# The constants of the first block, fetched later and used two strips later

## The chip, the cores and the metric

The kernel runs on one core of a Trainium2 chip. The metric is the time of one execution in microseconds (us) of device time, the median of several runs. The engines that matter are TensorE (PE, whose weight loads the profile lists apart as PEld), VectorE (DVE), ScalarE (ACT), GpSimd (POOL), and SyncE (SP), which here only issues the loads of weights.

## The reference

Two transformer blocks follow each other on 256 tokens of width 1024, in fp32. The change touches the start of the first:

```
h = rmsnorm(x, ln1_g)
qa, ka, va, qb, kb, vb, ga, gb = split(h @ w_in)            # w_in: 1024 x 5120
qa, ka, qb, kb = rope(rmsnorm per head of 64, gain), angles = positions * inv_freq
oa = dilated_attention(qa, ka, va)   # strides 1, 4, 16, banded masks
ob = banded_attention(qb, kb, vb, sinks)
mix = sigmoid(ga) * (oa @ w_branch_a) + sigmoid(gb) * (ob @ w_branch_b)
x = x + mix @ w_out;  x = x + relu(rmsnorm(x) @ w_up)^2 @ w_down
```

The second block has two layers with rope of its own, and differential attention whose factor is lam = exp(sum) − exp(sum) + init for each layer. Cosines and sines of both blocks, the masks and the lambdas are made once, early in the first block.

## The kernel before

Each engine has its own queue, written out by hand, and the queues meet at semaphores. Nothing is reordered: an instruction that waits holds back all that stands behind it on its engine.

A product in fp32 is made of three matmuls: weights and activations are split into a high part and the rest, and high by high, high by low and low by high are summed. A unit of weights is 1 MB (`raw`). SP loads it into one of five slots, once PE has used the unit that was there (`used`). ACT writes its high half (`split_hi`, whi, L493, four instructions), DVE then its low half (`split_lo`, wlo, L500, four instructions), and PE waits for the low half (`lo_done`).

The first projection goes by strips of 512 columns, two units each. Strip s takes PE 48 matmuls of 512 columns. Strips 0 to 6 are the loop `for s in range(S1_SOLID)` on ACT and on DVE. In its step s ACT reads the finished strip s − 1 out of PSUM (`read_proj1`, L653; it waits for PE's end of that strip) and splits units 2s + 2 and 2s + 3, that is strip s + 1; DVE follows with the low halves of the same units. So the step of the loop is one ahead of the strip whose weights it makes; "strip s + 1" below is always the strip that PE multiplies.

Between the splits stand the small works:

- POOL: memsets, the fetches of ten constants (positions, gains, sinks, lambda vectors), the factors of the first norm (`rms_pool`, L551 and L553; `rms_rstd` releases ACT's first read), half of them for the gates (`hrs`), and the causal parts of the masks behind `mask_mod`.
- DVE: `angles` (which waits for all ten fetches and for POOL's constants), `stride_masks`, `lambdas_sums`, later `lambdas` (waits for ACT's exponentials), `sum_squares` and `norm_heads` of the heads, token tile by token tile. The inverse root between these two is POOL's (L551, L553, a power).
- ACT: sines, cosines and the lambdas' exponentials behind `ang_ready` and `lam_sum`, with two loads of activation tables; `head_square` (L843), the squares of the heads' norms.

Behind strip 6 the first attention begins, in steps of one unit i. PE computes `scores(i)` only when DVE has written the negated row maximum of unit i − 1 (`top_ready`, ntop, L1065), and between the units it fills in matmuls of the gates' strips (`gate_piece`). DVE makes the maximum in `maxima`, which stands behind the third `norm_heads`.

Of the kernel before, what the change touches and what calls it, by code (L numbers as in the profile page):

```python
# [8 lines left out]
P = 128  # L9
# [143 lines left out]
ALU = mybir.AluOpType  # L153
# [4 lines left out]
def build(nc, x, positions, ln1_g, w_in, q_norm_a, k_norm_a, q_norm_b, k_norm_b, sinks, w_branch_a,  # L158
# [19 lines left out]
    with ctx:  # L178
# [71 lines left out]
        mask = little("mask", [P, 6, TOK], BF16)  # L250
        ident = little("ident", [P, P])
        dist = little("dist", [P, P], I32)
# [4 lines left out]
        inv = little("inv", [P, ROPES])  # L257
# [302 lines left out]
        def rms_pool(pool, i):  # L560
            for t in range(TT):
                pool.wait_ge(rms_sum, 2 * i + t + 1)
                rsqrt(pool, lrs[:, t:t + 1], mv[:, t, 1:2], 1.0 / DM, EPS1, rms_rstd)

        @block.gpsimd
        def _(pool):
            pool.memset(ident[:, :], 0.0)
            pool.drain()
            pool.affine_select(out=ident[:, :], in_=ident[:, :], compare_op=ALU.not_equal, fill=1.0,
                               base=0, pattern=[[-1, P]], channel_multiplier=1).then_inc(ident_ready, 1)  # L570
            pool.memset(half[:, :], -0.5)
            pool.memset(one_lam[:, :, :], 1.0)
            pool.wait_ge(hi_done, 2)
            with nc.allow_non_contiguous_dma(reason="positions, one to a partition"):
                pool.dma_start(pos_i[:, 0, :], positions.rearrange("a (t p) -> p (a t)", p=P)).then_inc(const_loaded, 16)
                pool.dma_start(pos_i[:, 1, :], positions_2.rearrange("a (t p) -> p (a t)", p=P)).then_inc(const_loaded, 16)
            for j, g in enumerate((q_norm_a, k_norm_a, q_norm_b, k_norm_b)):
                pool.dma_start(gain[:, j, :], g[0, :].partition_broadcast(P)).then_inc(const_loaded, 16)
            pool.dma_start(sink1[:, :], sinks[0, :].partition_broadcast(P)).then_inc(const_loaded, 16)
            pool.dma_start(sink2[:, :, :], swa_sink_2.partition_broadcast(P)).then_inc(const_loaded, 16)  # L580
            pool.dma_start(subg[:, :, :], diff_subln_g_2.partition_broadcast(P)).then_inc(const_loaded, 16)
            pool.dma_start(dlam[:, :, :, :], diff_lambda_2.partition_broadcast(P)).then_inc(const_loaded, 16)
            for j, f in enumerate(INV_FREQ):
                pool.memset(inv[:, j:j + 1], f)
            pool.memset(mask[:, :, :], 0.0)

            pool.iota(dist[:, :], [[1, P]], base=P, channel_multiplier=-1).then_inc(consts_set, 1)
            pool.drain()
            rms_pool(pool, 0)
            pool.drain()  # L590
            pool.tensor_scalar(hrs[:, :], lrs[:, :], 0.5, None, ALU.mult).then_inc(half_rstd, 1)
            pool.wait_ge(mask_mod, 1)
            for kind in range(5):
                pool.affine_select(out=mask[:, kind, P:TOK], in_=mask[:, kind, P:TOK], compare_op=ALU.is_ge,
                                   fill=NEG, base=0, pattern=[[-1, P]], channel_multiplier=1)
            for kind, least in ((0, 0), (5, 0), (3, 1)):
                pool.affine_select(out=mask[:, kind, 0:P], in_=mask[:, kind, 0:P], compare_op=ALU.is_ge,
                                   fill=NEG, base=-least, pattern=[[1, P]], channel_multiplier=-1)
            pool.drain().then_inc(mask_pool, 1)
            for i, (heads, _) in enumerate(NORMS):  # L600
                pool.wait_ge(head_ss, i + 1)
                rsqrt(pool, rstd[:, 0:heads], ssum[:, 0:heads], 1.0 / HD, EPS1, head_rstd)
            for s in range(S1_GATES, S1):
                pool.wait_ge(proj_out, 2 * s + 2)
                g = gates[:, :, (s - S1_GATES) * BW:(s - S1_GATES + 1) * BW]
                pool.tensor_scalar(g, g, 0.5, 0.5, ALU.mult, ALU.add).then_inc(gate_half, 1)
            rms_pool(pool, 1)
            for l in range(LAYERS):
                q = 3 * l
                norm_pool(pool, q)  # L610

                for j in range(HALF):
                    pool.wait_ge(o_act, UNITS * l + HALF + j + 1)
                    rsqrt(pool, drs[:, j:j + 1], dss[:, j:j + 1], 1.0 / (2 * HD), EPS2, drs_ready)
                norm_pool(pool, q + 1)
                norm_pool(pool, q + 2)
# [286 lines left out]
        def _(act):  # L903
# [9 lines left out]
            for s in range(S1_SOLID):  # L913
                if s == 1:
                    split_hi(act, 2 * s + 2)
                    read_proj1(act, s - 1)
                else:
                    if s > 0:
                        read_proj1(act, s - 1)
                    split_hi(act, 2 * s + 2)  # L920
                split_hi(act, 2 * s + 3)
                if s == 0:
                    rms_act(act, 0, (1,))
                if s == 2:
                    act.wait_ge(ang_ready, 1)
                    act.activation(sinb[:, :, :], ang[:, :, :], ACT.Sin)
                    act.activation(cosb[:, :, :], part[:, :, :], ACT.Sin).then_inc(trig_ready, 1)
                    act.wait_ge(lam_sum, 1)
                    act.activation(dexp[:, :, :], dsum[:, :, :], ACT.Exp).then_inc(lam_exp, 1)
                if s in (3, 4):  # L930
                    head_square(act, s - 3)
                if s == 6:
                    head_square(act, 2)
# [444 lines left out]
        def lambdas(dve):  # L1378
            dve.wait_ge(lam_exp, 1)
            for l, init in enumerate(LAMBDA_INIT):  # L1380
                dve.scalar_tensor_tensor(lam[:, l:l + 1], dexp[:, l, 0:1], init, dexp[:, l, 1:2], ALU.add, ALU.subtract)
                dve.tensor_scalar(subg[:, l, :], subg[:, l, :], 1.0 - init, None, ALU.mult)
            dve.drain()
            dve.tensor_copy(one_lam[:, :, 1:2], lam[:, :].unsqueeze(2))

        @block.vector
        def _(dve):
# [10 lines left out]
            for s in range(S1_SOLID):  # L1398
                for j in range(2):
                    split_lo(dve, 2 * s + 2 + j)  # L1400
                if s == 0:
                    angles(dve)
                    stride_masks(dve)
                    lambdas_sums(dve)
                if s == 3:
                    lambdas(dve)
                    sum_squares(dve, 0)
                if s == 4:
                    norm_heads(dve, 0)
                    sum_squares(dve, 1)  # L1410
                if s == 5:
                    norm_heads(dve, 1)
# [748 lines left out]
```

## Time and profile before

| | |
|---|---|
| time, median of 3 runs | 1322.57 us (1321.15 to 1324.18) |
| span of the profiled execution | 1321.2 us (no time beside the span is recorded for it) |
| PE busy | 1306.3 us, 99% |
| DVE busy | 925.2 us, 70% |
| ACT busy | 640.9 us, 49% |
| POOL busy | 70.0 us, 5% |
| mean granted clock of PE | 0.997 |

The busy shares are means over stages with different limits. Within the first 100 us DVE and ACT are at times as full as PE, so what a small work costs is read there from the idle time in front of the next instruction that waits, and from what released it.

### The profile page before, as it was taken

Reading aid. Unit: us, or ns where it says so; the run is one execution under the profiler, and the core shown is the slowest. Engines: PE = TensorE matmul, PEld = TensorE weight load, DVE = VectorE, ACT = ScalarE, POOL = GpSimd, SP = SyncE. Lnnn points to the kernel's source line nnn. Section 1 sums busy time; section 2 is a strip of 40 time slices with the busy share of each in tenths; the row PEclk is TensorE's granted clock in tenths of the full one; section 3 lists DMA queues with packets and bytes.
Section 4 is the critical chain, followed back from the end, with each engine's and each line's share of the span. In section 5 each row is a group of like instructions: output and inputs, shape, how many; then the busy total and the mean of one; then the engine's idle time right before and its main releaser. Section 6 shows DMA issues by size and latency. Waiting matters only on the chain.

```text
span 1321.2 us, 17217 instructions
## 1 busy us (share of the span) xinstructions
PE 1306.3 (99%) x6973; PEld 1102.8 (83%) x6973; DVE 925.2 (70%) x1188; ACT 640.9 (49%) x839; POOL 70.0 (5%) x145
## 2 busy tenths in 40 slices
PE   8999999999999999999999999999999999999997
PEld 7887788888888888887888888888888877888886
DVE  6698777766656666788876666776666888676665
ACT  6777635443335444457554444444443566544441
POOL 4121000000000000000300000000000003000000
PEclk9999999999999999999999999999999999999999
DMA  8543565555555555653565555465555444655550
GB/s 303 192 159 87 138 238 166 190 193 190 194 208 199 191 191 191 191 145 100 171 223 191 192 191 190 154 236 193 187 193 186 160 128 127 231 190 192 188 188 33
DMA packets 155167, 238.11 MB, mean 180 GB/s; under 512 B 4248, under 2 KB 110768, under 8 KB 155088
## 3 DMA queue, kind: packets, MB, share of 16 engines
q1 hardware_dynamic: 154704, 236.47, 54.7%
q8 instruction: 55, 0.90, 0.3%
q0 software_dynamic: 384, 0.54, 0.2%
q14 instruction: 24, 0.20, 0.0%
HBM read 235.95 MB, written 1.05 MB: 179 GB/s over the span
## 4 chain that ended last, share of the span: by engine, by line
issue 86%; PE 10%; POOL 2%; POOLq 1%; ACT 1%; DMA 0%; DVE 0%; SPq 0%; DVEq 0%; ACTq 0%
PE ps L1561 2%; PE ps L1563 2%; PE ps L1562 2%; POOLq L552 1%; POOL drs L553 1%; PE ps L1705 1%; PE ps L1628 1%; POOL lrs L553 1%; PE ps L1714 0%; DMA raw<-in_w_in_dram 0%; PE ps L1729 0%; ACT ebuf L734 0%; PE ps L1683 0%; PE ps L1603 0%; PE ps L1604 0%
## 5 line engine op out<-in xcount | busy, mean ns | idle before, releaser
L527 DVE TENSOR_TENSOR wlo<-raw,whi 128x2048 fp32r<-128x2048 f32 x172 | 391.8, 2287 | 129.2 <-ACT whi L519 129.2
L519 ACT ACTIVATE whi<-raw 128x2048 fp32r<-128x2048 f32 x197 | 369.8, 1905 | 22.3 <-DMA raw<-in_w_up_dram 11.1
L1924 PE MATMUL ps<-xt_both,whi 128*128 128x512 f32 x1504 | 358.7, 390 | 0.0
L1924 PEld LDWEIGHTS ps<-xt_both,whi 128*128 128x128 f32 x1504 | 279.1, 188 | 55.9
L1929 PEld LDWEIGHTS ps<-xt_both,wlo 128*128 128x128 f32 x1504 | 193.4, 191 | 7.6
L1241 DVE TENSOR_REDUCE hid_a<-ps 128x512 f32<-128x1024 f32 (+1 forms) x98 | 115.3, 1177 | 119.5 <-PE ps L1929 119.3
L1929 PE MATMUL ps<-xt_both,wlo 128*128 128x256 f32 x1504 | 195.7, 283 | 0.0
L1561 PE MATMUL ps<-whi,ht_hi 128*128 128x512 f32 x480 | 187.7, 391 | 0.0
L1562 PE MATMUL ps<-wlo,ht_hi 128*128 128x512 f32 x480 | 187.3, 390 | 0.0
L1563 PE MATMUL ps<-whi,ht_lo 128*128 128x512 f32 x480 | 186.8, 389 | 0.0
L877 ACT ACTIVATE hid_b<-hid_a 128x512 f32<-128x512 f32 x40 | 25.2, 631 | 236.5 <-DVE hid_a L1241 236.5
L1561 PE MATMUL ps<-whi,xt_both 128*128 128x512 f32 (+1 forms) x288 | 112.8, 392 | 0.0
L1562 PE MATMUL ps<-wlo,xt_both 128*128 128x512 f32 (+1 forms) x288 | 109.0, 378 | 0.0
L1563 PE MATMUL ps<-whi,xt_both 128*128 128x512 f32 (+1 forms) x288 | 109.0, 378 | 0.0
L1563 PEld LDWEIGHTS ps<-whi,ht_lo 128*128 128x128 f32 x480 | 90.1, 188 | 19.1
L1561 PEld LDWEIGHTS ps<-whi,ht_hi 128*128 128x128 f32 x480 | 90.3, 188 | 17.4
L1562 PEld LDWEIGHTS ps<-wlo,ht_hi 128*128 128x128 f32 x480 | 90.3, 188 | 16.8
L892 ACT ACTIVATE ht_hi<-hid_b 128x512 fp32r<-128x512 f32 x36 | 22.8, 633 | 94.1 <-DVE hid_b L1264 94.1
L500 DVE SCALAR_TENSOR_TENSOR wlo<-raw,g_cols,whi 128x512 fp32r<-128x512 f32 x80 | 56.1, 767 | 13.9 <-ACT whi L493 13.9
L1561 PEld LDWEIGHTS ps<-whi,xt_both 128*128 128x128 f32 x288 | 54.2, 188 | 12.0 <-issue 2.7
L1563 PEld LDWEIGHTS ps<-whi,xt_both 128*128 128x128 f32 x288 | 54.2, 188 | 10.4
L1562 PEld LDWEIGHTS ps<-wlo,xt_both 128*128 128x128 f32 x288 | 54.3, 189 | 8.6
(233 smaller groups left out, 1340.6 us busy)
## 6 DMA issues: line engine op xcount, KB each, us to landing
raw<-in_ffn_w_in_dram SPq DMA_DIRECT2D x80, 1024.0 KB
raw<-in_ffn_w_out_dram SPq DMA_DIRECT2D x44, 1024.0 KB
raw<-in_w_in_dram SPq DMA_DIRECT2D x36, 1024.0 KB
raw<-in_w_up_dram SPq DMA_DIRECT2D x16, 1024.0 KB
raw<-in_w_down_dram SPq DMA_DIRECT2D x16, 1024.0 KB
raw<-in_w_out_dram SPq DMA_DIRECT2D x8, 1024.0 KB
raw<-in_ffn_w_in_dram SPq DMA_DIRECT2D x16, 512.0 KB
raw<-in_w_out_dram SPq DMA_DIRECT2D x8, 512.0 KB
```

The source lines that it names most:

```text
L500: m = dve.scalar_tensor_tensor(wlo[j][:, cols], raw[j][:, cols], g_cols[:, k:k + 1], whi[j][:, cols].bitcast(F32), ALU.mult, ALU.subtract)
L519: act.activation(whi[j][:, :], raw[j][:, :], ACT.Copy).then_inc(hi_done, 1)
L527: dve.tensor_tensor(wlo[j][:, :], raw[j][:, :], whi[j][:, :].bitcast(F32), ALU.subtract).then_inc(lo_done, 1)
L553: pool.tensor_tensor(dst, dst, half[:, 0:dst.shape[-1]], ALU.pow).then_inc(done, 1)
L877: act.activation(hid_b[:, 0, :], hid_a[:, 0, :], ACT.Silu).then_inc(hid_act, 2)
L892: act.activation(ht_hi[s % 2][:, 0:2, :], hidden2, ACT.Copy).then_inc(ht_hi_done, 2)
L1241: return dve.tensor_reduce(hid_a[:, j, k * TOK:(k + n) * TOK].rearrange("p (k n) -> p k n", k=n), ps[:, b:b + n, :].rearrange("p k (j n) - ...
L1561: pe.matmul(o, hi[:, k, tok], block_of(whi, u, b, width), start=start, stop=False)
L1562: pe.matmul(o, hi[:, k, tok], block_of(wlo, u, b, width), start=False, stop=False)
L1563: return pe.matmul(o, lo[:, k, tok], block_of(whi, u, b, width), start=False, stop=stop)
L1924: pe.matmul(o(k).rearrange("p (j n) -> p j n", j=2), whi[w][:, block(b, k)], xt_both[:, :, b, :], start=b == 0, stop=False)
L1929: m = pe.matmul(o(k)[:, 0:TOK], wlo[w][:, block(b, k)], xt_hi[:, b, :], start=False, stop=b == KD - 1)
```

## The change

Three moves; no work is added or dropped.

```
             pool.memset(one_lam[:, :, :], 1.0)
-            pool.wait_ge(hi_done, 2)
+            for j, f in enumerate(INV_FREQ):
+                pool.memset(inv[:, j:j + 1], f)
+            pool.memset(mask[:, :, :], 0.0)
+            pool.iota(dist[:, :], [[1, P]], base=P, channel_multiplier=-1).then_inc(consts_set, 1)
+            pool.drain()
+            rms_pool(pool, 0)
+            pool.drain()
+            pool.tensor_scalar(hrs[:, :], lrs[:, :], 0.5, None, ALU.mult).then_inc(half_rstd, 1)
             with nc.allow_non_contiguous_dma(reason="positions, one to a partition"):
...
             pool.dma_start(dlam[:, :, :, :], diff_lambda_2.partition_broadcast(P)).then_inc(const_loaded, 16)
-            for j, f in enumerate(INV_FREQ):
-                pool.memset(inv[:, j:j + 1], f)
-            pool.memset(mask[:, :, :], 0.0)
-            pool.iota(dist[:, :], [[1, P]], base=P, channel_multiplier=-1).then_inc(consts_set, 1)
-            pool.drain()
-            rms_pool(pool, 0)
-            pool.drain()
-            pool.tensor_scalar(hrs[:, :], lrs[:, :], 0.5, None, ALU.mult).then_inc(half_rstd, 1)
             pool.wait_ge(mask_mod, 1)
...
-                if s == 2:
+                if s == 3:
                     act.wait_ge(ang_ready, 1)
                     act.activation(sinb[:, :, :], ang[:, :, :], ACT.Sin)
...
-                if s == 0:
+                if s == 2:
                     angles(dve)
                     stride_masks(dve)
                     lambdas_sums(dve)
                 if s == 3:
-                    lambdas(dve)
                     sum_squares(dve, 0)
                 if s == 4:
+                    lambdas(dve)
                     norm_heads(dve, 0)
                     sum_squares(dve, 1)
```

On POOL the fetches, which waited for the high halves of units 0 and 1, now stand behind `hrs`; what stood behind them goes ahead of them. On DVE the block of angles, masks and sums moves from behind the low halves of step 0 (units 2 and 3, strip 1) to behind those of step 2 (units 6 and 7, strip 3).

On ACT, around steps 2 and 3 of the loop (whi is the high half of a unit, square the heads' squares, proj the read of a strip), before:

```order
L926 ACT_TABLE_LOAD
L926 ACTIVATE sinb<-ang 128x80
L927 ACTIVATE cosb<-part 128x80
L929 ACT_TABLE_LOAD
L929 ACTIVATE dexp<-dsum 128x4
L653 ACTIVATE proj_80<-ps,lrs 128x64 x4
L653 ACTIVATE proj_80<-ps,lrs 128x256
L653 ACTIVATE proj_80<-ps,lrs 128x64 x4
L653 ACTIVATE proj_80<-ps,lrs 128x256
L493 ACTIVATE whi_66<-raw_52,g_cols 128x512 x4
L493 ACTIVATE whi_67<-raw_53,g_cols 128x512 x4
L843 ACTIVATE square_87<-proj_80 128x1536
```

Of the change, from the same two high halves on (line numbers are one lower there):

```order
L493 ACTIVATE whi_66<-raw_52,g_cols 128x512 x4
L493 ACTIVATE whi_67<-raw_53,g_cols 128x512 x4
L925 ACT_TABLE_LOAD
L925 ACTIVATE sinb<-ang 128x80
L926 ACTIVATE cosb<-part 128x80
L928 ACT_TABLE_LOAD
L928 ACTIVATE dexp<-dsum 128x4
L842 ACTIVATE square_87<-proj_80 128x1536
L652 ACTIVATE proj_80<-ps,lrs 128x512 x2
```

The sines and the exponential stood ahead of the read of strip 2, and now stand between the high halves of strip 4 and the first square.

On DVE, from the second unit of step 3 to the first head norm (wlo is the low half of a unit, lam and subg are the lambdas' work, ssum the sum of squares, L1198 begins `norm_heads`), before:

```order
L500 SCALAR_TENSOR_TENSOR wlo_60<-raw_53,g_cols,whi_67 128x512 x4
L1381 SCALAR_TENSOR_TENSOR lam<-dexp 128x1
L1382 TENSOR_SCALAR subg<-subg 128x128
L1381 SCALAR_TENSOR_TENSOR lam<-dexp 128x1
L1382 TENSOR_SCALAR subg<-subg 128x128
L1384 COPY one_lam<-lam 128x2
L1189 TENSOR_REDUCE ssum<-square_87 128x24
L500 SCALAR_TENSOR_TENSOR wlo_56<-raw_49,g_cols,whi_63 128x512 x4
L500 SCALAR_TENSOR_TENSOR wlo_57<-raw_50,g_cols,whi_64 128x512 x4
L1198 TENSOR_TENSOR proj_80<-proj_80,rstd 128x1536
```

Of the change:

```order
L500 SCALAR_TENSOR_TENSOR wlo_60<-raw_53,g_cols,whi_67 128x512 x4
L1188 TENSOR_REDUCE ssum<-square_87 128x24
L500 SCALAR_TENSOR_TENSOR wlo_56<-raw_49,g_cols,whi_63 128x512 x4
L500 SCALAR_TENSOR_TENSOR wlo_57<-raw_50,g_cols,whi_64 128x512 x4
L1380 SCALAR_TENSOR_TENSOR lam<-dexp 128x1
L1381 TENSOR_SCALAR subg<-subg 128x128
L1380 SCALAR_TENSOR_TENSOR lam<-dexp 128x1
L1381 TENSOR_SCALAR subg<-subg 128x128
L1383 COPY one_lam<-lam 128x2
L1197 TENSOR_TENSOR proj_80<-proj_80,rstd 128x1536
```

The five instructions of the lambdas moved from ahead of the sum of squares to behind the low halves of strip 5, directly ahead of the first head norm. The orders of PE and SP are the same in both kernels.

## Rows read from the trace of the kernel before

**Rows 1.** The page: span, and busy time of PE.

```profile
span 1321.2 us, 17217 instructions
...
PE 1306.3 (99%) x6973; PEld 1102.8 (83%) x6973; DVE 925.2 (70%) x1188; ACT 640.9 (49%) x839; POOL 70.0 (5%) x145
```

**Rows 2.** Windows, one strip: length; busy of PE, PEld, DVE, ACT, POOL; clock, DMA.

```profile
66.40:77.30 10.90, 10.90 (x49) 9.01 (x48) 10.66 (x17) 6.47 (x12) 5.08 (x2) 1.00 0.59 192
```

**Rows 3.** Timeline of ACT: start, us, instruction, [idle before, released by].

```profile
26.15 2.48 ACT L653 ACTIVATE proj<-ps,lrs 128x256 f32<-128x256 f32 x10 [0.28 <-POOL lrs L553]
...
40.17 1.28 ACT L926 ACT_TABLE_LOAD   x1
...
44.87 2.48 ACT L653 ACTIVATE proj<-ps,lrs 128x64 f32<-128x64 f32 x10 [1.45 <-PE ps L1563]
...
52.31 1.49 ACT L843 ACTIVATE square<-proj 128x1536 f32<-128x1536 f32 x1
55.75 1.27 ACT L653 ACTIVATE proj<-ps,lrs 128x512 f32<-128x512 f32 x2 [1.94 <-PE ps L1563]
56.90 5.01 ACT L493 ACTIVATE whi<-raw,g_cols 128x512 fp32r<-128x512 f32 x8
```

**Rows 4.** Timeline of DVE, 25 to 96 us.

```profile
25.27 0.17 DVE L1344 CAST pos_f<-pos_i 128x4 f32<-128x4 int32 x1
...
30.30 5.58 DVE L500 SCALAR_TENSOR_TENSOR wlo<-raw,g_cols,whi 128x512 fp32r<-128x512 f32 x8
...
49.82 5.39 DVE L500 SCALAR_TENSOR_TENSOR wlo<-raw,g_cols,whi 128x512 fp32r<-128x512 f32 x8 [6.70 <-ACT whi L493]
55.13 0.15 DVE L1381 SCALAR_TENSOR_TENSOR lam<-dexp 128x1 f32<-128x1 f32 x1
...
55.78 1.75 DVE L1189 TENSOR_REDUCE ssum<-square 128x24 f32<-128x1536 f32 x1
59.49 5.39 DVE L500 SCALAR_TENSOR_TENSOR wlo<-raw,g_cols,whi 128x512 fp32r<-128x512 f32 x8 [1.97 <-ACT whi L493]
64.80 1.75 DVE L1198 TENSOR_TENSOR proj<-proj,rstd 128x1536 f32<-128x1536 f32 x1
...
71.90 5.38 DVE L500 SCALAR_TENSOR_TENSOR wlo<-raw,g_cols,whi 128x512 fp32r<-128x512 f32 x8
...
88.12 0.81 DVE L1189 TENSOR_REDUCE ssum<-square 128x10 f32<-128x640 f32 x1
...
92.11 0.83 DVE L1198 TENSOR_TENSOR proj<-proj,rstd 128x640 f32<-128x640 f32 x1 [1.85 <-POOL rstd L553]
...
95.69 0.15 DVE L1065 TENSOR_SCALAR ntop<-top 128x1 f32<-128x1 f32 x1
```

**Rows 5.** POOL's first fetch, and the last of the ten, us to landing.

```profile
13.41 0.94 POOL L575 DMA_DIRECT2D pos_i<-in_positions_dram  x1 [11.79 <-ACT whi L493]
...
dlam<-in_diff_lambda_dram POOLq DMA_DIRECT2D x1, 256.0 KB, 3.9
```

**Rows 6.** Timeline of PE's weight loads (PEld), 22 to 152 us.

```profile
22.75 0.19 PEld L1561 LDWEIGHTS ps<-whi,xt_both 128*128 128x128 f32 x1 [0.41 <-DVE wlo L500]
...
96.02 0.52 PEld L1705 LDWEIGHTS ps<-qkt 64*128 64x128 f32 x6 [0.35 <-DVE ntop L1065]
...
151.40 0.42 PEld L1714 LDWEIGHTS ps<-ident,ebuf 128*128 128x128 f32 x4 [1.23 <-DVE ebuf L1091]
```

**Rows 7.** PE's first strip, and windows: length, PE busy, granted clock, DMA share, GB/s.

```profile
8.99 3.73 PE L1628 MATMUL ps<-whi,xt_both 128*128 128x512 f32 x8 [1.98 <-ACT whi L493]
...
9.00:10.00 1.00, 1.00 (x3) 0.56 1.06 414
10.00:12.00 2.00, 2.00 (x6) 0.50 1.03 409
12.00:13.00 1.00, 1.00 (x4) 0.73 1.04 389
...
142.00:152.00 10.00, 9.00 (x68) 1.00 0.51 157
```

## The prediction

> **What bounds the kernel now.** I read the page first. TensorE (PE) is busy for 1306.3 of 1321.2 us [rows 1], so an edit on another engine moves the time only if it makes PE wait, or ends a wait of PE. Next I read the stretch that the change touches. Every strip of the first projection is 48 matmuls, and the matmuls of the strips follow each other without a gap: from 66.40 to 77.30 us PE is busy for all 10.90 us, and VectorE (DVE) for 10.66 of the same 10.90 [rows 2]. Both engines are full there; only PE is the bound, since DVE works one to two strips ahead.
>
> Then the timelines of ScalarE (ACT) and DVE, for their idle time (in brackets behind a row). The block of sines on ACT runs from 40.17 to 44.87 − 1.45 = 43.42 us, and behind it ACT had to wait 1.45 us for PE anyway [rows 3]. The angles, masks and lambda sums on DVE run from 25.27 to 30.30, when DVE goes on with strip 2. DVE then idles 6.70 us before 49.82, for ACT's high halves, and 1.97 us before 59.49, for the same reason [rows 4]. From 59.49 to 88.93 no row of DVE's shown has such idle time: what DVE is late by at 64.80 it is still late by at 88.12.
>
> Last, PE's loads, to see where it next needs DVE [rows 6]. Strip 6 begins where the window of [rows 2] ends, at 77.3; of DVE's low halves for it, eight in 5.38 us from 71.90, the four that PE needs first are ready at 74.59 [rows 4], 2.7 us early. The tight place is the second step of the first attention. PE may not compute the scores of unit 1 before DVE has written the negated maximum of unit 0 (ntop, 95.69 + 0.15 = 95.84 us) [rows 4]. PE loads for these scores at 96.02, and the profile names exactly this release [rows 6]. Here DVE is 0.18 us ahead, no more.
>
> **The change, part by part.**
>
> *POOL.* Ahead of the factors only memsets and the iota are left, on an idle engine. The factors can come earlier: ACT waited 0.28 us for them at 26.15 [rows 3]. ACT can win that much, but its later reads wait for the end of a strip on PE, as at 44.87, and lose it again. The only wait of PE's in that region, 0.41 us at 22.75, is for DVE's low halves [rows 6], which this edit doesn't touch. So the gain lies between 0 and 0.41 us; I take 0. The ten fetches, each at no more than the 0.94 us of the first, issue within 9.4 us behind the factors, which were there when ACT read them at 26.15, so by 35.6; the last and largest then lands 3.9 us later [rows 5], by 39.5. Their first reader, DVE's angles, now stands behind the low halves of strip 3, at 49.82 − 6.70 = 43.12 us. Nothing waits; the cover is 3.6 us at the worst.
>
> *DVE's 5.03 us block (25.27 to 30.30)* goes into the 6.70 us hole before 49.82, with 1.67 us to spare [rows 4]. Taking it out of its old place makes the low halves of strip 2 earlier, where PE did not wait for them: gain 0. Its releases come at about 46.3 (angles), 47.3 (masks) and 48.2 us (sums). POOL's mask work then runs beside the low halves at 49.82. In its old place it ran beside those of 30.30, which took 5.58 us against 5.39 [rows 4]: 0.2 us at most, and DVE waits behind them anyway.
>
> *ACT's sines* come behind both high halves of strip 4, where the square of 52.31 used to start [rows 3]. All their inputs are ready by 48.2. Their price is that of their old place: 43.42 − 40.17 = 3.25 us. Behind them the square ends at 52.31 + 3.25 + 1.49 = 57.05 instead of 53.80. The hole ACT had there, 1.94 us before 55.75 [rows 3], takes up most; the read of strip 3 starts at 57.05, or 0.12 us sooner by the overlap that rows 55.75 and 56.90 show, instead of 55.75. ACT is late by 1.18 to 1.30 us; I take 1.24. The next high halves, the DVE rows waiting for them at 59.49, and the sum of squares of 55.78 (now about 57.1, in the enlarged hole) follow: DVE is 1.24 us late at 59.49.
>
> *The lambdas* took 55.13 to 55.78, 0.65 us, in front of that hole and so for nothing [rows 4]. Now they stand behind the low halves of strip 5, in the full stretch: 0.65 us more. DVE is 1.24 + 0.65 = 1.89 us late at 64.80.
>
> *Where the 1.89 us go.* At 71.90 they leave the strip's low halves 0.8 us ahead of 77.3 [rows 2, 4]: PE doesn't wait yet. At 88.12 the sum of squares for the third head norm is 1.89 us late. DVE's idle 1.85 us before 92.11 looks like a cushion but isn't: it is the time of POOL's power, which starts from that very sum, so the release moves too [rows 4]. The maximum then is written at 95.84 + 1.89 = 97.73. PE's load starts between 0 and 0.18 us behind that (0.18 is what lay between the two before), at 97.73 to 97.91 instead of 96.02: a wait of 1.71 to 1.89. **I take 1.8 us.** Everything after this on PE is one queue, and DVE is as late as PE is, so none of it comes back: +1.8 us.
>
> On the price of the sines the Trainium skill can be weighed against the trace (ScalarE: Activation LUTs, What ACT_TABLE_LOAD costs): it counts 1.28 us for the load and about 1.38 us of drain for every switch of table set. The rows agree with the 1.28, but show no drain around it: from the start of the first load to the end of the exponential, with two switches, all is 3.25 us [rows 3]. By the page two switches would be about 5.3 us, an estimate, and the block 2.8 us longer.
>
> **The sum.** The profiled span is 1321.2 us [rows 1]; no time beside the span is recorded for that execution, but it agrees with the fastest of the three runs (1321.15) and lies 1.4 us under their median. 1321.2 + 1.8 = 1323.0; on the median, 1322.57 + 1.8 = **1324.4 us**, +0.14%. With the overlap and the release at their bounds the step is 1.65 to 1.95 us; if the early 0.41 us were all gained, 1.25 at the least.
>
> **Rivals.**
>
> 1. *The delay is given back in the attention.* PE has one real wait later in this stage, 1.23 us at 151.40 for DVE [rows 6]. If that wait hung on a chain with no PE or DVE step of after 96 us in it, it would shrink by up to 1.2: 1323.2 us. Against it: the probabilities come from maxima, which come from PE's scores. The same rival holds the case that DVE's delay is smaller than counted (something on ACT or POOL runs faster): 1322.6 to 1323.2.
>
> 2. *Slower: the new wait drops PE's clock.* The granted clock fell to 0.50, the lower level of 1.2 GHz, soon after 9.0 us, when PE had stood still for 1.98 us before 8.99; until it was back it cost (1 − 0.56) + 2 × (1 − 0.50) + (1 − 0.73) = 1.7 us [rows 7]. The wait of 1.23 us before 151.40 [rows 6] left it at 1.00 [rows 7]. The new wait of 1.8 lies nearer to the first, but is surrounded by dense matmuls. It decides if the clock falls: 1324.4 + 1.7 = 1326.1 us. The Trainium skill (TensorE: Matmul & The Clock Gate, What's actually happening) says that the slow clock is the default and activity lifts it, which agrees with these rows and doesn't say which way this case falls.
>
> 3. *Slower: the table switches cost more behind the high halves than in their old place.* If each of the two cost one load (1.28) more, ACT is late by another 2.56, DVE by 1.89 + 2.56 = 4.45 us at 64.80; the low halves of strip 6 come at 79.04, PE waits 1.7 us at 77.3 and the rest of 4.4 us at 96.02: 1322.57 + 4.4 = 1327.0 us. Against it stands that the old place shows no such thing [rows 3].
>
> 4. *Faster:* early fetches disturbed the weights' loads more than the waits show. No wait for a load is named near 13 to 23 us, so I can price it only by PE's 0.41 us; with a step at 96 us that fails to appear, 1322.2.
>
> **How the numbers follow.** Forecast as worked out 0.60 (own range 1323.6 to 1325.2, the step at its bounds and 0.6 us of scatter above and below); rival 1 0.17; rival 2 0.13; rival 3 0.05; rival 4 0.05. The bound for telling a change, 0.2%, is 2.65 us. Slower than that: rivals 2 and 3, and 0.06 of the forecast, for the scatter of the runs (1321.15 to 1324.18): 0.24. Faster: 0.04, out of rivals 1 and 4 by the same scatter. The range leaves out rival 3 and the low end of rival 4: 1322.3 to 1326.4.
>
> **What would show it.** Right: DVE's block behind 43.1 us and no longer idle than 1.7 us before the next low halves; a square on ACT ending near 57.05; DVE's first row of the head norm near 66.7 instead of 64.80; a sum of squares near 90.0; ntop near 97.6; PE's load for the second scores near 97.8 with 1.7 to 2.1 us idle before it, named as a wait for ntop; the rest of PE's queue in step with before, 1.7 to 1.8 us later. Wrong: PE without idle time at that place, a wait of PE at 77.3, a clock under 1.00 around 98 us, or a shift at 200 us unlike that at 100 us.

## The result, and the profile after

The changed kernel takes 1324.85 us (median of 22 runs, 1322.98 to 1327.30). The kernel before, on the same chip, takes 1322.35 us (22 runs, 1321.02 to 1324.18). The ratio is 1.0019, with an interval of 1.0014 to 1.0025: slower, by 2.5 us between the medians and 1.96 us between the lowest times. The interval is clear of no change, but its upper end lies over the bound of 0.2%, so a slowdown beyond that bound is neither shown nor excluded.

The page of the changed kernel says as little as [rows 1] did. DVE and ACT are as busy as before; only the span is longer:

```profile
span 1325.0 us, 17217 instructions
...
PE 1309.6 (99%) x6973; PEld 1105.3 (83%) x6973; DVE 925.4 (70%) x1188; ACT 640.7 (48%) x839; POOL 67.5 (5%) x145
```

This execution took 1326.85 us, so 1.85 us lie around its span, and it is one of the six longest of the 22. Its span is 3.8 us above that of [rows 1]. Where these lie is seen in PE's weight loads (start, duration, instruction, idle time before and its releaser; line numbers are one lower than before):

```profile
23.31 0.19 PEld L1560 LDWEIGHTS ps<-whi,xt_both 128*128 128x128 f32 x1 [0.37 <-DVE wlo L500]
...
98.28 0.52 PEld L1704 LDWEIGHTS ps<-qkt 64*128 64x128 f32 x6 [2.07 <-DVE ntop L1064]
...
102.76 0.73 PEld L1704 LDWEIGHTS ps<-qkt 64*128 64x128 f32 x6 [0.55 <-issue]
...
155.24 0.42 PEld L1713 LDWEIGHTS ps<-ident,ebuf 128*128 128x128 f32 x4 [1.23 <-DVE ebuf L1090]
```

Against [rows 6], and against this further row of the kernel before, the load for unit 2, there are three parts:

```profile
98.92 0.73 PEld L1705 LDWEIGHTS ps<-qkt 64*128 64x128 f32 x6 [0.35 <-issue]
```

- Strip 1 begins at 23.31 instead of 22.75 us: 0.56, ahead of everything that the change could delay. The start differs as much between executions of one program (`e12` below).
- The load for the scores of unit 1 had 0.35 us of idle time before it, and now has 2.07: a new wait of 1.72 us for `ntop`.
- From that load to the load for unit 2 it takes 102.76 − 98.28 = 4.48 us, where before it took 98.92 − 96.02 = 2.90: 1.58 us more, with no wait for another engine in it.

The wait of 1.23 us further on is as long as before. The third part is PE's clock, in the windows of PE (length, busy, granted clock, DMA share, GB/s):

```profile
98.00:99.00 1.00, 0.72 (x7) 1.00 0.00 0
99.00:100.00 1.00, 1.00 (x3) 0.59 0.00 0
100.00:101.00 1.00, 1.00 (x3) 0.50 0.00 0
101.00:102.00 1.00, 1.00 (x4) 0.50 0.00 0
102.00:103.00 1.00, 1.00 (x5) 0.70 0.00 0
103.00:105.00 2.00, 2.00 (x13) 1.00 0.00 0
```

Behind the standstill the granted clock fell to 0.50, the lower of its two levels (1.2 GHz), for some 3.4 us: rival 2 of the prediction, in this execution.

How DVE came to be late is in its timeline:

```profile
43.58 0.17 DVE L1343 CAST pos_f<-pos_i 128x4 f32<-128x4 int32 x1
...
48.62 0.42 DVE L1375 TENSOR_REDUCE dsum<-dprod 128x4 f32<-128x256 f32 x1
50.36 5.40 DVE L500 SCALAR_TENSOR_TENSOR wlo<-raw,g_cols,whi 128x512 fp32r<-128x512 f32 x8 [1.33 <-ACT whi L493]
57.63 1.75 DVE L1188 TENSOR_REDUCE ssum<-square 128x24 f32<-128x1536 f32 x1 [1.88 <-ACT square L842]
61.23 5.39 DVE L500 SCALAR_TENSOR_TENSOR wlo<-raw,g_cols,whi 128x512 fp32r<-128x512 f32 x8 [1.85 <-ACT whi L493]
66.54 0.15 DVE L1380 SCALAR_TENSOR_TENSOR lam<-dexp 128x1 f32<-128x1 f32 x1
...
67.19 1.75 DVE L1197 TENSOR_TENSOR proj<-proj,rstd 128x1536 f32<-128x1536 f32 x1
...
94.49 0.83 DVE L1197 TENSOR_TENSOR proj<-proj,rstd 128x640 f32<-128x640 f32 x1 [1.84 <-POOL rstd L553]
...
98.08 0.15 DVE L1064 TENSOR_SCALAR ntop<-top 128x1 f32<-128x1 f32 x1
```

and the cause of its first part in ACT's:

```profile
52.79 1.28 ACT L925 ACT_TABLE_LOAD   x1
...
55.83 0.20 ACT L928 ACTIVATE dexp<-dsum 128x4 f32<-128x4 f32 x1
56.11 1.49 ACT L842 ACTIVATE square<-proj 128x1536 f32<-128x1536 f32 x1
57.51 1.25 ACT L652 ACTIVATE proj<-ps,lrs 128x512 f32<-128x512 f32 x2
58.65 5.01 ACT L493 ACTIVATE whi<-raw,g_cols 128x512 fp32r<-128x512 f32 x8
```

The read of strip 3 at 57.51 no longer has idle time before it, where [rows 3] had 1.94 us. With the 0.56 us of the start taken off, DVE is late by 61.23 − 59.49 − 0.56 = 1.18 us at the low halves, by 67.19 − 64.80 − 0.56 = 1.83 at the first head norm, and by 98.08 − 95.69 − 0.56 = 1.83 at `ntop`, against [rows 4].

### The profile page after: what moved, and what is told of

It is laid out like the page before. It is cut to its first block, busy times and chain, and to the rows that moved or that the text cites. A ratio compares the mean times of both kernels' runs of the same rounds, so it can differ in the third digit from the quotient of the medians.

```text
span 1325.0 us, 17217 instructions
## 1 busy us (share of the span) xinstructions
PE 1309.6 (99%) x6973; PEld 1105.3 (83%) x6973; DVE 925.4 (70%) x1188; ACT 640.7 (48%) x839; POOL 67.5 (5%) x145
## 4 chain that ended last, share of the span: by engine, by line
issue 88%; PE 5%; POOL 2%; POOLq 1%; ACT 1%; DVE 1%; DMA 0%; DVEq 0%; SPq 0%; ACTq 0%
POOLq L552 1%; POOL drs L553 1%; PE ps L1560 1%; PE ps L1561 1%; PE ps L1562 1%; POOL rstd L553 1%; PE ps L1704 1%; PE ps L1627 1%; POOL lrs L553 1%; PE ps L1713 0%; DMA raw<-in_w_in_dram 0%; PE ps L1728 0%; DVE wlo L500 0%; ACT ebuf L733 0%; ACT whi L493 0%
```

## The experiments

All ran in five rounds beside the kernel before. Three groups of four shared a chip: `e1` to `e4` (the kernel before at 1322.70 us, 33 runs), `e5` to `e8` (1321.76 us, 33 runs) and `e9` to `e12` (1323.05 us, 24 runs). "The wait" is the idle time of PE's loads before the scores of unit 1, less the usual 0.35 us. The ratio with its interval is not the quotient of the two medians; where the two part, as in `e12`, the interval decides.

### One part of the change at a time

`e1`: the change, with the lambdas back in their old place (DVE's loop).

```diff
                 if s == 3:
+                    lambdas(dve)
                     sum_squares(dve, 0)
                 if s == 4:
-                    lambdas(dve)
```

> The changed kernel with one part undone: the lambdas stand again ahead of the first sum of squares, in DVE's idle time there. Theory (PE's new wait of 1.72 us for ntop is 1.24 us of ACT's sines and 0.65 us of the lambdas, less the 0.18 us that DVE was ahead): DVE's first head norm starts 0.65 us sooner than in the changed kernel, the wait shrinks by 0.65 us to about 1.1, and the time is 0.65 us or a little more under the changed kernel's, about 1.1 to 1.8 us over before. Rival (the lambdas are hidden, the wait is the sines' alone): the wait stays at 1.7 us and the time at that of the changed kernel, 2.5 us over before.

`e2`: the kernel before, with the lambdas alone moved from step 3 to step 4 (the same two lines the other way round).

> The kernel before with one part of the change alone: the lambdas stand behind the low halves of strip 5. Theory: 0.65 us of delay on DVE from the first head norm on, 0.47 to 0.65 us of wait on PE ahead of the second scores, and 0.5 us over before, with the clock at its upper level. Rival (a delay on DVE is absorbed between 65 and 96 us): no wait, no difference.

`e3`: the kernel before, with ACT's sines alone moved.

```diff
-                if s == 2:
+                if s == 3:
                     act.wait_ge(ang_ready, 1)
```

> The kernel before with one part of the change alone: the sines and exponentials on ACT one step later, angles and fetches where they were. Theory: the square of the first head norm ends 3.25 us later, DVE is 1.24 us late from its next low halves on, PE waits 1.06 to 1.24 us ahead of the second scores, time 1.1 to 1.2 us over before, and up to 0.7 more if the clock falls behind a wait of this length too. Rival (the table switches cost more in the new place): block longer than 3.3 us, wait over 1.3 us, time 2 us over before or more.

`e4`: the change, with POOL's queue as it was before (the memsets, the iota and `hrs` go with the factors).

```diff
             pool.memset(one_lam[:, :, :], 1.0)
...
-            rms_pool(pool, 0)
...
+            pool.wait_ge(hi_done, 2)
...
             pool.dma_start(dlam[:, :, :, :], diff_lambda_2.partition_broadcast(P)).then_inc(const_loaded, 16)
...
+            rms_pool(pool, 0)
```

> The changed kernel with POOL's order as before (fetches ahead of the factors); the moves on DVE and ACT stay. Theory (the wait of 1.72 us and the clock behind it are all of the difference): as the changed kernel, 2.3 to 2.7 us over before. Rival (0.5 to 0.7 us of the difference come from POOL's move at the start, where the profiled execution of the changed kernel was 0.5 us late by 17 us): 1.8 us over before, and the start at the times of before.

The same row of PE's loads, first for `e1`, then `e2`, `e3` and `e4`:

```profile
96.19 0.52 PEld L1704 LDWEIGHTS ps<-qkt 64*128 64x128 f32 x6 [1.43 <-DVE ntop L1064]
```

```profile
97.67 0.52 PEld L1705 LDWEIGHTS ps<-qkt 64*128 64x128 f32 x6 [0.91 <-DVE ntop L1065]
```

```profile
97.61 0.52 PEld L1705 LDWEIGHTS ps<-qkt 64*128 64x128 f32 x6 [1.45 <-DVE ntop L1065]
```

```profile
98.18 0.52 PEld L1705 LDWEIGHTS ps<-qkt 64*128 64x128 f32 x6 [2.09 <-DVE ntop L1065]
```

| kernel | what is moved | wait, us | median, us | ratio (interval) |
|---|---|---|---|---|
| `e2` | lambdas | 0.56 | 1323.64 | 1.0003 (0.9994 to 1.0011) |
| `e1` | all but the lambdas | 1.08 | 1323.20 | 1.0008 (0.9999 to 1.0017) |
| `e3` | sines | 1.10 | 1323.44 | 1.0008 (0.9999 to 1.0017) |
| `e4` | all but POOL's queue | 1.74 | 1325.05 | 1.0016 (1.0007 to 1.0025) |

The wait adds up: sines 1.10, lambdas 0.56 alone or 1.72 − 1.08 = 0.64 on top of the sines. Moving DVE's block and POOL's fetches adds nothing to it: `e1` has both moves and `e3` neither, with the same wait, and `e4` without POOL's has that of the change. The times can't confirm this: of the parts only `e4` has an interval clear of 1, and `e2`, with the shortest wait, has a higher median than `e1` and `e3`. That the parts make the wait is shown by the waits.

### The same work where there is room

`e5`: the change, but the sines one step later still, behind the second square, at a place where, in the kernel before, ACT sits idle for 3.14 us until PE ends strip 4 (the read at 66.63 us), and the lambdas in front of the third head norm, where DVE waits for POOL. ACT's place in the kernel before:

```profile
66.63 1.57 ACT L653 ACTIVATE proj<-ps,lrs 128x256 f32<-128x256 f32 x4 [3.14 <-PE ps L1563]
```

```diff
-                if s == 3:
+                if s in (3, 4):
+                    head_square(act, s - 3)
+                if s == 4:
                     act.wait_ge(ang_ready, 1)
...
-                if s in (3, 4):
-                    head_square(act, s - 3)
...
                 if s == 4:
-                    lambdas(dve)
                     norm_heads(dve, 0)
...
             split_lo_half(dve, 2 * S1_GATES + 4, 0)
+            lambdas(dve)
             norm_heads(dve, 2)
```

> The changed kernel with two of its works put where the engines idle: sines and exponentials one more step later on ACT, behind the square of the second head norm (an idle time of 3.1 us before the kernel's read at 66.63), the lambdas in DVE's idle time of 1.85 us ahead of the third head norm, where it waits for POOL. POOL's order and the block of angles are those of the change. Theory (only the places of sines and lambdas cost): DVE is on time at the first head norm (64.8), no wait for ntop beyond the 0.35 us of before, time within 0.1% of before. Rival (the block of angles in its new place, or POOL's move, costs something as well): 0.5 us or more over before.

Measured: 1321.85 us, ratio 1.0002 (0.9993 to 1.0011). The step is gone, and so is the wait for `ntop` before unit 1:

```profile
94.63 0.52 PEld L1704 LDWEIGHTS ps<-qkt 64*128 64x128 f32 x6 [0.35 <-DVE ntop L1064]
```

On ACT the read of strip 3 has its idle time back, and the block costs the same 65.15 + 0.21 − 62.12 = 3.24 us in its third place:

```profile
54.36 1.27 ACT L652 ACTIVATE proj<-ps,lrs 128x512 f32<-128x512 f32 x2 [1.95 <-PE ps L1562]
...
62.12 1.28 ACT L927 ACT_TABLE_LOAD   x1
...
65.15 0.21 ACT L930 ACTIVATE dexp<-dsum 128x4 f32<-128x4 f32 x1
```

On DVE the lambdas shorten the wait for POOL's power to 1.18 us, from 1.85 in [rows 4], and nothing behind it moves:

```profile
90.73 0.83 DVE L1197 TENSOR_TENSOR proj<-proj,rstd 128x640 f32<-128x640 f32 x1 [1.18 <-POOL rstd L553]
```

The prediction called this idle time no cushion for work that stands ahead of the sum of squares. For work behind that sum it is one.

### Useful or idle work in the wait

`e8`: the change, with five pieces of the gates instead of three ahead of the scores of unit 1, and one less at two later steps.

```diff
-QK1_FILL, GATE_FILL, BRANCH_FILL = 1, (3,) * 13 + (2,) * 3, {16: 3, 17: 3, 18: 2}
+QK1_FILL, GATE_FILL, BRANCH_FILL = 1, (5,) + (3,) * 5 + (2, 3, 3, 2) + (3,) * 3 + (2,) * 3, {16: 3, 17: 3, 18: 2}
```

> The changed kernel with useful work in the new wait: five pieces of the gates' strips instead of three ahead of the scores of unit 1 (GATE_FILL), one piece less in each of steps 6 and 9, where DVE's maxima come 3 us and more before PE needs them. Theory (PE has 1.72 us to spare at that place and none is lost elsewhere): the wait shrinks by 1.38 us to 0.3 to 0.4, the time is 0.3 to 0.6 us over before. Rival (the steps that gave a piece now wait as long as was won): wait shrinks, but new waits of PE for DVE or ACT between 115 and 135 us, time 1.5 us or more over before.

Measured: 1323.10 us, ratio 1.0013 (1.0005 to 1.0022), 1.34 us over the kernel before: about half of what was hoped. The wait shrank to 0.37 us, but a new one of 0.50 us came before the scores of unit 5, ahead of the two steps that gave a piece:

```profile
95.91 0.52 PEld L1704 LDWEIGHTS ps<-qkt 64*128 64x128 f32 x6 [0.72 <-DVE ntop L1064]
...
110.86 0.52 PEld L1704 LDWEIGHTS ps<-qkt 64*128 64x128 f32 x6 [0.85 <-DVE ntop L1064]
```

It comes from DVE. With the pieces earlier, ACT reads the gates earlier, and POOL's work on them now runs beside a multiplication of DVE's, which takes 1.14 us where it takes 0.29 in `e12`, with POOL idle beside it:

```profile
107.11 1.47 POOL L605 TENSOR_SCALAR gates<-gates 128x1024 f32<-128x1024 f32 x1 [3.36 <-ACT gates L685]
107.58 1.14 DVE L1204 TENSOR_TENSOR proj<-proj,gain 128x128 f32<-128x128 f32 x1
```

That POOL's work is what lengthens this row is read from the two lying side by side in one profile; no run here separates it.

`e6`: the change, with 14 transposes of the identity, read by nobody, ahead of the scores of unit 1. It was to show whether the part of the median beyond the wait is PE's clock.

```diff
+                if i == 1:
+                    for _ in range(14):
+                        pe.transpose(ps[:, 7, 0:P], ident[:, :], ident[:, :])
                 if i < HALF:
                     scores(pe, i)
```

> The changed kernel with 14 transposes of the identity (into a free PSUM bank, results unused) ahead of PE's scores of unit 1, so that PE has work while DVE is late; DVE is as late as before. Theory (behind the wait of 1.72 us the granted clock falls in part of the executions, at 1.6 us a time, and that makes 0.6 to 0.7 us of the median): the clock stays at its upper level around 98 us in nearly all executions, no times above 1326.5 us, median 0.5 to 0.7 us under the changed kernel's, 1.8 us over before. Rival (the clock has no part in the median): same as the changed kernel, 2.5 us over before; if the transposes are slower than the wait, more.

Measured: 1324.08 us, ratio 1.0019 (1.0010 to 1.0028), 2.32 us over the kernel before. The transposes took 1.68 us and no wait was left (0.36 us idle); the granted clock is 1.00 from 95 to 104 us in its profile. The highest time, 1326.46 us, stayed under the 1326.5 expected, but the median did not come down, so the expectation failed. Something else took part of it in this profile: 0.86 us of idle time in PE's loads at 835.23 us, which of the other profiles only that of `e7` has (1.14 us). ACT's longest wait for a weight of the feed-forward part was 5.0 and 5.5 us in these two, 3.4 to 4.1 in the other twelve.

`e9`: the same with seven matmuls of 512 columns instead.

```diff
+                if i == 1:
+                    for _ in range(7):
+                        pe.matmul(ps[:, 7, :], xt_hi[:, 0, 0:P], block_of(whi, 2 * S1_SOLID, 0), start=True, stop=True)
```

> The changed kernel with seven matmuls of 512 columns ahead of the scores of unit 1, of real weights and tokens, written to an idle PSUM bank and read by nobody: some 1.5 us of dense work where PE stood still. Theory (the part of the 2.5 us beyond the wait of 1.8 is PE's clock, which falls behind the standstill in a part of the executions): no load of PE has more than 0.6 us in front of it at this place, no window from 96 to 105 us has a clock below 1.00, the times more than 3.5 us above the fastest are gone, and the median is 1.7 to 2.1 us over the kernel before. Rival (the upper times come from elsewhere, such as the loads of weights): median 2.3 to 2.7 us over the kernel before, with the same upper group as the control.

`e11`: the change with the wait made longer, by two more sums of squares on DVE ahead of the third head norm.

```diff
+            dve.wait_ge(head_sq, 3)
+            for _ in range(2):
+                dve.tensor_reduce(ssum[:, 0:10], square1[:, 0:10 * HD].rearrange("p (h d) -> p h d", d=HD),
+                                  AX.X, ALU.add)
+                dve.drain()
             sum_squares(dve, 2)
```

> The changed kernel with two more sums of squares on DVE (the same reduction, done three times) ahead of the third head norm, about 1.8 us: the wait of PE before the scores of unit 1 is 3.4 to 3.8 us in place of 1.72. Theory (additive wait, and a clock that falls in the more executions the longer PE stands still): 1.8 us more than the control for the wait and 0.5 to 1.2 more for the clock, a median of 4.8 to 5.6 us over the kernel before, and a granted clock below 1.00 behind the wait in its profile. Rival (the wait is additive and the clock has no part in the median): 4.1 to 4.5 us over the kernel before.

`e12`: the changed kernel unaltered, beside them.

> The changed kernel once more, on the same chip as the runs beside it: 2.2 to 2.8 us over the kernel before; if the wait's clock falls in a part of the executions, a group of times 4 to 6 us over the fastest time of the kernel before, and a gap before it or not.

| kernel | wait, us | strip 1 from, us | span, us | median, us (runs) | ratio (interval) |
|---|---|---|---|---|---|
| `e12` | 1.73 | 21.23 | 1321.4 | 1324.70 (8) | 1.0022 (1.0010 to 1.0033) |
| `e9` | 0.14, and 1.55 of matmuls | 23.56 | 1323.8 | 1325.46 (11) | 1.0016 (1.0007 to 1.0025) |
| `e11` | 3.51 | 21.83 | 1325.0 | 1326.77 (5) | 1.0032 (1.0020 to 1.0045) |

`e12` is the same program as the profiled run of the changed kernel, and its loads read:

```profile
21.23 0.19 PEld L1560 LDWEIGHTS ps<-whi,xt_both 128*128 128x128 f32 x1 [0.39 <-DVE wlo L500]
...
96.20 0.52 PEld L1704 LDWEIGHTS ps<-qkt 64*128 64x128 f32 x6 [2.08 <-DVE ntop L1064]
...
99.12 0.73 PEld L1704 LDWEIGHTS ps<-qkt 64*128 64x128 f32 x6 [0.36 <-issue]
```

The wait is the same to 0.01 us. Strip 1 begins 23.31 − 21.23 = 2.08 us earlier than in the profile of the result, and behind the wait it takes 2.92 us instead of 4.48, with the clock at 1.00 throughout: 1.56. Together 3.64 us, and the spans differ by 3.6. So two executions of one program differ by more than the change is worth, by the start and by the clock behind the wait. Against the kernel before, `e12` starts 1.52 us earlier [rows 6], and its load for unit 1 comes 0.18 later: a step of 1.70 us, and 1.52 + 0.2 = 1.7 in the spans.

`e9` is later than `e12` by 2.33 us at strip 1 and by 2.36 at the scores of unit 2, with no fall of the clock: its profile differs by the start alone.

```profile
23.56 0.19 PEld L1560 LDWEIGHTS ps<-whi,xt_both 128*128 128x128 f32 x1 [0.38 <-DVE wlo L500]
...
98.54 0.52 PEld L1704 LDWEIGHTS ps<-qkt 64*128 64x128 f32 x6 [0.49 <-DVE ntop L1064]
...
101.48 0.73 PEld L1704 LDWEIGHTS ps<-qkt 64*128 64x128 f32 x6 [0.36 <-issue]
```

None of its times is above 1326.41, while three of the eight of `e12` lie at 1327.39 to 1327.74: as the theory of the clock has it. But its median is 2.4 us over the kernel before, not 1.7 to 2.1, as the rival has it. Its times fall in two groups, five at 1323.32 to 1324.40 and six at 1325.46 to 1326.41, and the profiled one, with its late start, is in the upper. So the median hangs on how many of so few runs fall in which group, and does not decide.

`e11` waits 3.51 us, and behind that the clock fell in its profile:

```profile
98.58 0.52 PEld L1709 LDWEIGHTS ps<-qkt 64*128 64x128 f32 x6 [3.86 <-DVE ntop L1064]
```

```profile
99.00:100.00 1.00, 1.00 (x7) 1.00 0.00 0
100.00:101.00 1.00, 1.00 (x4) 0.60 0.00 0
101.00:102.00 1.00, 1.00 (x4) 0.50 0.00 0
102.00:103.00 1.00, 1.00 (x4) 0.50 0.00 0
```

Its median is 3.7 us over the kernel before and 2.1 over `e12`, where the wait is 1.78 longer. That is under what either theory expected (4.1 at the least). The wait is additive; that the clock falls in more executions when PE stands still longer is not shown.

### The start

`e7`: the kernel before, with 22 transposes instead of 6 ahead of the first projection, where PE stands still for 1.98 us [rows 7].

```diff
-            for _ in range(6):
+            for _ in range(22):
```

> The kernel before, with 22 instead of 6 transposes of the identity ahead of the first projection, where PE waits 1.98 us for ACT's first high half; their results are unused. Theory (the scatter of the kernel before, 1321.0 to 1324.2, comes from the clock that falls behind this wait in part of the executions): fewer times above 1323, median 0.5 to 1.2 us under before, the fastest as before. Rival (the scatter has another origin, or short transposes don't hold the clock): same distribution as before; later by up to 0.5 us if the transposes outlast the wait.

Measured: 1323.18 us, ratio 1.0011 (1.0002 to 1.0019): slower, a miss. Its profile begins strip 1 at 21.94 us, earlier than the kernel before, but has the 1.14 us of idle time in PE's loads, at 834.85, told of at `e6`. Whether that made the median is open.

`e10`: `e5`, with six matmuls of 256 columns at that place instead, on the tokens' high parts, read by nobody.

```diff
+            pe.wait_ge(xt_hi_done, 1)
+            for _ in range(6):
+                pe.matmul(ps[:, 3, 0:2 * P].rearrange("p (k n) -> p k n", k=2), xt_hi[:, 0, 0:P], xt_hi[:, 0:2, 0:P], start=True, stop=True)
```

> The variant with the sines in ACT's hole and the lambdas in DVE's wait for POOL (which measured 0.1 us over the kernel before), with six matmuls of 256 columns on tokens ahead of the first projection. If PE's clock falls in the first 13 us because PE stands still before 9 us, and dense work prevents it, the first strip's start comes 1 to 1.7 us earlier: median 1 to 1.5 us under the kernel before. If the first strips are bound by loads and splits instead, or the clock falls all the same: median within 0.5 us of the kernel before, or up to 1 us above it by the work added.

Measured: 1321.95 us (1321.29 to 1322.71), ratio 0.9994 (0.9986 to 1.0003): 1.1 us under the kernel before between the medians, which the interval can't tell from no change, and 2.75 us under `e12`. Its lowest time is about that of the kernel before (1321.41); what is missing are the upper ones, since 12 of the 24 runs of the kernel before lie at 1323.41 to 1324.34. The mean granted clock of each execution goes with that: nine of those 12 have 0.997, the 12 lower ones and all eleven of `e10` have 0.998 or 0.999; of the eleven of `e5`, without the six matmuls and on another chip, four have 0.997. Its first eight matmuls of strip 0, in PE's timeline:

```profile
8.10 1.20 PE L1627 MATMUL ps<-whi,xt_both 128*128 128x512 f32 x4 [0.69 <-ACT whi L493]
9.80 1.20 PE L1627 MATMUL ps<-whi,xt_both 128*128 128x512 f32 x4 [0.51 <-ACT whi L493]
```

They take 2.4 us and wait for the weights; those of the kernel before took 3.73 us at a granted clock of 0.50 to 0.56 [rows 7]. By itself this row doesn't show what the six matmuls do, for the profile of `e5`, which lacks them, has the same pace:

```profile
8.46 1.21 PE L1627 MATMUL ps<-whi,xt_both 128*128 128x512 f32 x4 [1.67 <-ACT whi L493]
10.17 1.19 PE L1627 MATMUL ps<-whi,xt_both 128*128 128x512 f32 x4 [0.49 <-ACT whi L493]
```

That they prevent the slow start in all executions is suggested by eleven times, and not shown.

## Why the prediction was right

**The forecast.** 1324.4 us was predicted and 1324.85 measured. The chain of causes of the wait held step by step, and its terms can be set against the profile. That the whole step came so near is in part luck: the medians moved by 2.5 us and not by 1.8, and the kernel before was 0.22 us faster over 22 runs than over the first three.

- *POOL's queue, for nothing*: right for the wait. The last fetch issued at 31.76 us (35.6 at the worst was the bound) and landed 5.9 us later, not 3.9; DVE's angles at 43.58 still had no wait. `e4` has the same wait with the old order. Whether the new order moves the start is not settled: with the old one four profiles began strip 1 at 22.75 to 23.87 us, with the new one six of eight did before 22 (`e7` and `e10`, which fill the start, left out). `e5`, with the new order and no wait, shows no gain in time.
- *DVE's block into its hole*: right, though it took 48.62 + 0.42 − 43.58 = 5.46 us instead of 5.03. The hole covered that; 1.33 us of idle time were left, 1.67 were forecast.
- *The sines*: 3.25 us forecast, 55.83 + 0.20 − 52.79 = 3.24 measured. DVE late by 1.24 forecast, 1.18 measured; 1.10 of it reach PE in `e3`, behind the slack of up to 0.18 us that DVE had.
- *The lambdas*: 0.65 us forecast, 67.19 − 66.54 = 0.65 measured on DVE, 0.56 to 0.64 at PE.
- *Nothing given back on DVE*: right. 1.83 us late at the first head norm, and 1.83 at `ntop`. The wait for POOL's power moved along (1.84 us, as before).
- *The wait*: 1.8 us forecast (1.65 to 1.95), 1.72 to 1.74 measured in three profiles of this order. PE's load came 0.05 us behind `ntop`, in the bounds of 0 to 0.18.

**The rivals.** Rival 1 (given back in the attention) fell: the later wait is 1.23 us in every profile, whatever came ahead of it. Rival 3 (dearer table switches) fell: 3.24 us in two new places. By the Trainium skill (ScalarE: Activation LUTs, What ACT_TABLE_LOAD costs) two switches would be some 5.3 us, an estimate; no place of the block shows a drain beside its two loads of 1.28. Rival 4 (a gain from later fetches, and no step at 96 us) fell: the step is there, and `e5`, where it is taken away, is not faster than the kernel before.

Rival 2 was put as a case that holds or not, with a chance of 0.13. It holds in a part of the executions: the same wait was followed by a clock of 0.50 in the profile of the result (1.58 us lost, 1.7 forecast), and by 1.00 in those of `e4` and `e12`. The Trainium skill (TensorE: Matmul & The Clock Gate, What's actually happening) has the slow clock as the default that activity lifts. In the first 150 us of these profiles it fell only behind a standstill, which agrees; but a standstill of one and the same length did not always bring it down. "A clock under 1.00 around 98 us" was one of the prediction's own signs of being wrong, and in the profiled execution of the result it came: that one took 1326.85 us, near the 1326.1 of rival 2 and not near the forecast.

**What the prediction had wrong.** It said that the span of 1321.2 us agreed with the lowest of the three times. Spans stand 1.8 us under their time in these runs, so that execution took about 1323.0 us, an estimate, above its median. The forecast was made on the median and did not suffer, but a sum on the span would have been read 1.8 us too low. Its "0.6 us of scatter" can stand only for medians, which lay between 1321.76 and 1323.05 us in the four sets of runs of the kernel before. Single executions differ by far more: by 2.9 to 4.8 us within one of these sets, and by 4.3 and 4.6 us in the two sets of the changed kernel.

**What stays open.** The medians differ by 2.5 us, of which the wait is 1.72 and the clock behind it some. How much is not settled. The six longest executions of the result have a mean granted clock of 0.996 to 0.997 and the seven shortest 0.998 to 0.999, but a fall in the first strip lowers this mean as one behind the wait does. In the control the same two kernels differ by 1.65 us between medians and by 2.4 between means. With the wait filled the highest times were absent (`e9`), and the median was not lower.

## What to carry to other kernels

A work that costs nothing in one place can reach the end from another on the same engine, though its duration stays the same. Look behind the new place for the next idle time whose releaser does not depend on the work itself: ACT's wait for PE took two of the 3.25 us here, and DVE's wait for POOL ahead of the third head norm took all of the lambdas in `e5`.

When the step to be explained is under the scatter of single executions, set two profiles of the same program beside each other first, and compare waits and not spans: the wait was the same to 0.01 us in two profiles whose spans lay 3.6 us apart.

## What the runs showed of the hardware

The first strip sets much of the difference between profiles. In five of the fourteen its first eight matmuls took 3.71 to 3.78 us, and strip 1 began at 22.75 to 23.56 us; in seven they took 1.2 us twice with 0.5 us of waiting between, and strip 1 began at 20.84 to 21.94. The two others are `e12` (3.16 us, strip 1 at 21.23) and `e2` (1.20 and 2.07 us, strip 1 at 23.87). One program can do either: the changed kernel began strip 1 at 23.31 us in one profile and at 21.23 in the other.

What follows keeps that difference in most of them. From the wait of 1.23 us near 151 us to the end of the span it takes 1169.8 to 1169.9 us in eleven profiles, 1169.4 in `e11`, and 1170.5 and 1170.9 in `e6` and `e7`, with their idle time before 835 us.

The granted clock of a window does not show all of this. In the profile of the result strip 0 ran at the pace of the lower level:

```profile
8.88 3.78 PE L1627 MATMUL ps<-whi,xt_both 128*128 128x512 f32 x8 [0.58 <-ACT whi L493]
```

Eight matmuls in 3.78 us are as slow as the eight of 3.73 us in [rows 7], but the column reads 1.00 here:

```profile
9.00:10.00 1.00, 1.00 (x3) 1.00 1.05 403
10.00:11.00 1.00, 1.00 (x4) 1.00 1.04 422
```

The count of matmuls in each microsecond (3 or 4 here from 9 to 13 us, and 5 to 7 in `e10` from 10 us on) tells more. The trace shows why: its clock records begin only 13.85 us into the span in this execution, and 5.71 us in the kernel before, and ahead of the first record the column reads 1.00. The pace of strip 0 in `e4` and `e9` (3.78 us each) is hidden in the same way; their records begin at 13.09 and 14.26 us.

Work in the standstill ahead of the first strip had different outcomes: 16 more transposes gained nothing (`e7`), and six matmuls of 256 columns went with the narrowest scatter of all these kernels, 1.42 us between lowest and highest time (`e10`). The two stand on different kernels and chips, so that the kind of work makes the difference is not shown.
